# Every second block of a weight stream issued by GpSimd instead of SyncE, in an eight-core decoder block

### What is the reference?

```python
mod = silu(c) @ w_ada + b_ada
shift1, scale1, gate1, shift2, scale2, gate2 = split(mod, 6)
xn = rmsnorm(h, g_pre1) * (1 + scale1) + shift1
x_pool, q_lat, kv_lat, k_rope, gate_a, gate_b = split(xn @ w_in, ...)
y_pool = multiscale_pool(x_pool, w_pool_group, pool_scale) @ w_pool_o
y_mla = latent_attention(q_lat, kv_lat, k_rope, ...) @ w_mla_o
merged = sigmoid(gate_a) * y_pool + sigmoid(gate_b) * y_mla
h = h + gate1 * rmsnorm(merged @ w_out, g_post1)
xn2 = rmsnorm(h, g_pre2) * (1 + scale2) + shift2
# peer: 8 heads x top-16 of 128 x 128 experts; every token gathers 128 rows of
# expert_u and 128 of expert_v: sum over experts of gate * gelu(xn2 . u) * v
h = h + gate2 * rmsnorm(peer(xn2, ...), g_post2)
```

### What does the change do?

Blocks 16, 18, ..., 44 of the stream (15 of 50) are issued by GpSimd, between its last small work and its first gather, each after the same wait for its slot. They signal semaphores of their own, one for each slot, and a reader waits on the semaphore of the engine that issued its block. SyncE issues the other 35 in order.

```diff
+BY_POOL = range(2 * RING, len(STREAM) - KH * 2, 2)
...
+        s_ring_pool = [sem(f"block_loaded_by_pool{i}") for i in range(RING)]
...
         def ring_ready(kind, b):
             j = PLACE[kind, b]
-            return s_ring[j % RING], 16 * (j // RING + 1)
+            same = [i for i in range(j % RING, j + 1, RING) if (i in BY_POOL) == (j in BY_POOL)]
+            return (s_ring_pool if j in BY_POOL else s_ring)[j % RING], 16 * len(same)
...
         def _(sp):
             for j, (kind, b) in enumerate(STREAM):
+                if j in BY_POOL:
+                    continue
                 if j >= RING:
...
                 nc.gpsimd.tensor_copy(wr[:, :, :, i * ROPE:(i + 1) * ROPE], wq[:, :, :, NOPE:QK]).then_inc(s_wr, 1)
+
+            for j in BY_POOL:
+                k0, b0 = STREAM[j - RING]
+                pool.wait_ge(s_ada if k0 == "A" else s_wused, b0 + 1)
+                nc.gpsimd.dma_start(ring[:, j % RING, :, :], wstream[j, :, 0:BLOCK].rearrange("p (k n) -> p k n", k=4)
+                                    ).then_inc(s_ring_pool[j % RING], 16)
 
             for n in range(FULL):
```

More of the change, by code:

```diff
@@ L68 @@
 assert len(PLACE) == N_W + N_A
+BY_POOL = range(2 * RING, len(STREAM) - KH * 2, 2)
+assert all(STREAM[j] not in X_AFTER + LAT_AFTER + (TABLES_AFTER, ("W", W_QUERY - 1)) for j in BY_POOL)
 GAINS = (GATE1, SCALE2, GATE2)
```

### Where does the old version spend its time?

The page is one execution under the profiler, slowest core; times in us unless marked ns, Lnnn a source line. Parts: engine busy times, 40 slices in busy tenths (PEclk is TensorE's granted clock), DMA queues, the critical chain, the costliest instruction groups (busy, mean ns, idle before and its releaser), DMA issues.

```text
span 393.0 us, 3081 instructions; the slowest of 8 cores (390.2 to 393.0 us)
## 1 busy us (share of the span) xinstructions
PE 246.5 (63%) x969; PEld 95.9 (24%) x969; DVE 217.3 (55%) x438; ACT 105.9 (27%) x292; POOL 86.0 (22%) x92
## 2 busy tenths in 40 slices
PE   0528689999752973984427566574662555666963
PEld 0528585435210222442002001010100110000110
DVE  2779728878483213170398666973349733343352
ACT  1342203122300022232207222072220622222324
POOL 4024020000000000025114443136321253322500
PEclk9956688899985897799555855657555585555698
DMA  7999999999999999999999999999999999999991
GB/s 196 316 333 319 302 358 318 339 335 343 341 339 339 336 342 333 343 329 341 334 340 337 330 330 343 324 346 328 338 337 337 333 333 329 325 334 334 332 301 57
DMA packets 18133, 126.76 MB, mean 323 GB/s; under 512 B 2035, under 2 KB 2307, under 8 KB 3523
## 3 DMA queue, kind: packets, MB, share of 16 engines
q0 software_dynamic: 9648, 67.11, 50.7%
q1 hardware_dynamic: 8290, 59.30, 45.3%
q10 hardware_dynamic: 180, 0.16, 0.1%
HBM read 126.31 MB, written 0.26 MB: 322 GB/s over the span
## 4 chain that ended last, share of the span: by engine, by line
DMA 52%; PE 23%; DVE 13%; ACT 5%; issue 3%; POOL 2%; SPq 2%; POOLq 0%; DVEq 0%
DMA raw<-in_expert_uv,eidx 29%; PE bank L874 20%; DMA ring<-in_wstream 18%; DMA raw<-in_expert_uv,last_idx 5%; DVE mod L603 3%; DVE raw L851 2%; PE bank L924 2%; SPq L341 1%; POOL raw L407 1%; ACT wd L561 1%; POOL raw L417 1%; ACT L553 1%; ACT L539 1%; ACT wg L557 1%; DVE cand L819 1%
## 5 line engine op out<-in xcount | busy, mean ns | idle before, releaser
L874 PE MATMUL bank<-raw,wd 128*64 128x512 f32 x256 | 107.7, 953 | 87.1 <-ACT wd L561 84.3
L851 DVE SCALAR_TENSOR_TENSOR raw<-raw,xn2d 128x1024 f32<-128x1024 f32 x64 | 77.9, 1224 | 93.0 <-DMA raw<-in_expert_uv,eidx 89.8
L407 POOL DMA_INDIRECT raw<-in_expert_uv,eidx x61 | 65.4, 1072 | 236.9 <-DVE eidx L826 118.7
L603 DVE SCALAR_TENSOR_TENSOR mod<-ring,csm,mod 128x512 f32<-128x512 f32 (+1 forms) x64 | 66.0, 1031 | 10.8 <-DMA ring<-in_wstream 5.3
L874 PEld LDWEIGHTS bank<-raw,wd 128*64 128x64 f32 x256 | 19.2, 191 | 173.5 <-ACT wd L561 160.3
L553 ACT ACTIVATE gel<-actv 128x1 f32<-128x1 f32 x64 | 12.9, 201 | 136.3 <-DVE raw L851 136.3
L874 PE MATMUL bank<-ring,xw 128*64 128x512 f32 (+1 forms) x80 | 26.2, 695 | 1.2 <-DMA ring<-in_wstream 1.2
L561 ACT ACTIVATE wd<-keep,wg 128x64 f32<-128x64 f32 x64 | 22.2, 347 | 2.1
L557 ACT ACTIVATE wg<-gate,gel 128x1 f32<-128x1 f32 x64 | 18.8, 294 | 2.1
L874 PE MATMUL bank<-ring,xn2T 128*64 128x256 f32 x128 | 17.2, 430 | 0.7 <-ACT xn2T L521 0.7
L924 PE MATMUL bank<-latw,xa 128*128 128x160 f32 x64 | 13.4, 377 | 5.8 <-ACT xa L450 5.8
(11 more groups left out here) (192 smaller groups left out, 264.6 us busy)
## 6 DMA issues: line engine op xcount, KB each, us to landing
ring<-in_wstream SPq DMA_DIRECT2D x50, 1024.0 KB, 18.9
latw<-in_lat_w SPq DMA_DIRECT2D x2, 832.0 KB, 26.5
tab<-in_tab SPq DMA_DIRECT2D x1, 1571.5 KB, 37.2
xa<-in_xa SPq DMA_DIRECT2D x1, 1536.0 KB, 21.1
key_sb<-in_keys SPq DMA_DIRECT2D x1, 1024.0 KB, 24.9
raw<-in_expert_uv,eidx POOLq DMA_INDIRECT x61, 20.5
xa<-in_xa SPq DMA_DIRECT2D x1, 512.0 KB, 10.2
wkT<-in_k_upT SPq DMA_DIRECT2D x1, 256.0 KB, 34.5
```

The lines of the kernel that those rows point to most:

```text
L407: nc.gpsimd.indirect_dma_start(raw[:, n % NB].rearrange("p a d -> p (a d)"), None, expert_uv, index).then_inc(s_got[n % NB], 16)
L603: last = v.scalar_tensor_tensor(m, rows_in, csm[:, 2, k:k + 1], m, ALU.mult, ALU.add)
L851: v.scalar_tensor_tensor(raw[:, n % NB, 0, :], raw[:, n % NB, 0, :], 1.0, xn2d[:].rearrange("p e n -> p (e n)"), ALU.mult, ALU.mult, accum ...
L874: return nc.tensor.matmul(o, l, r, start=bool(first), stop=bool(last))
```

### How fast was the old version?

| what | before |
|---|---|
| time, median of 3 runs | 396.88 us (395.72 to 401.62) |
| the profiled execution: its time, its span on the slowest core | 395.39 us, 393.0 us |
| spans of the 8 cores | 390.2 to 393.0 us |
| busy: PE, DVE, ACT, POOL | 246.5, 217.3, 105.9, 86.0 us |
| first gather issued | 174.41 us |
| chain of waits: DMA, PE, DVE | 52%, 23%, 13% of the span |

### Faster or slower?

The kernel now needs 0.62% more time.

| | before | changed |
|---|---|---|
| median of 22 runs each | 396.46 us | 398.39 us |
| ratio, 95% interval | | 1.0062 (1.0049 to 1.0075) |
| the profiled execution: its time, its span on the slowest core | 395.39, 393.0 us | 399.56, 397.7 us |
| spans of the 8 cores, and their mean | 390.2 to 393.0, 391.9 us | 391.1 to 397.7, 394.6 us |
| first gather issued on the slowest core | 174.41 us | 179.59 us |

The change costs 0.6%, about 2.5 us by the ratio: small, but clear of the noise.

What follows compares the result with a forecast made beforehand. DMA transfers bound the kernel: 67.1 + 59.3 MB at 334 to 341 GB/s take 371 to 379 us, beside a start of some 10 us and a slow tail. Change 0 us, give or take 2: 396.8 us, range 393.5 to 401.0.

Steps and rivals of the forecast that it cites:

- the DMA engines bound the kernel, and no byte is removed: Nearly end to end: engines 90% busy or more in 38 of 40 slices; 15.7 MB only moves from q1 to GpSimd's queue.
- GpSimd has room for 15 issues: Before the first gather: GpSimd idles 118.67 us; at about 1 us each, the 15 issues fit seven times over.
- order can change: Two queues share the engines, so blocks may land out of order and the choice of experts may come later; 0 us expected.
- A delay below that costs nothing: When gathers begin, at 174.4 us, some 2.9 MB or 8.6 us of stream transfers remain; a shorter delay is free.
- The window that the prediction took for the moved blocks: Stretch where the moved blocks are issued and used: DMA share 1.00 at 341 GB/s.
- The change from stream to gathers: At 174.4 us: 8.6 us of transfers left as slack; earlier gathers gain nothing, as the engines are full.
- The prediction's way to a loss: Landing out of order delays experts some 17 us, engines run dry 8 to 9, about 405.5 us; slower by over 2%: 0.09.
- a queue that already has full engines behind it gains nothing from being fed earlier: SyncE's queue in the stream: no longer held up by every second block's slot, yet no gain.

### Why was the prediction wrong?

It forecast no change, 396.8 us. The kernel became 0.6% slower (ratio 1.0062, interval 1.0049 to 1.0075, 398.39 us), inside the stated range but not "0 us".

- **Right: the DMA engines bound the kernel, and no byte is removed.** The two queues carried 126.4 MB before and after, and the gathers ran at 332 to 334 GB/s in both.
- **Right: GpSimd has room for 15 issues.** They cost it 0.53 us each (forecast: about 1 us), and it still waited 26 us for its first gather's indices.
- **Right: order can change.** "A block wanted now may land after one wanted later" is what happened. On one core block 16, issued by GpSimd at 61.4 us, landed at 73.7; block 15, issued by SyncE at 46.8 behind seven others, landed at 82.2. TensorE wanted block 15 first.
- **Wrong, and the step that failed: "A delay below that costs nothing", that being 8.6 us.** That slack is the part of the stream that is left when the gathers begin; it looks at the end of the stream alone. The window that the prediction took for the moved blocks began at 107 us, but the first two were issued from 61 us on. The delay struck in the stream's middle. TensorE frees the slots, so when it waits 6 to 8 us for block 15, as on 6 of 8 cores, the issues behind those slots come as late, and just before 110 us only two blocks are under way. The rate fell to 267 to 332 GB/s in 107 to 120 us on 7 of 8 cores, where before it was 335 to 345. In 110 to 113 us the DMA engines of the slowest core were busy for 0.51 of the time, where it had been 0.99. The bytes missed in 91 to 144 us are worth 2.8 us on the mean of the cores, which is what the mean span grew by.
- **The change from stream to gathers itself held.** The prediction's way to a loss was engines that run dry there because the experts are chosen late. The gathers began 5.2 us later on the slowest core, but the DMA engines stay 90% busy or more around that time. They had run thin 70 us earlier.
- **Too short: "a queue that already has full engines behind it gains nothing from being fed earlier".** Nothing was gained, as it said. But "full" came from a ring of 8 slots, in which a few late frees leave two blocks under way.

**The main cause.** Blocks 16 and 18 go into an empty second queue while the first holds a backlog of about 30 us, and that queue takes half of the transfers (2.61 MB against 2.53 in 67 to 82 us). On the six cores that waited 6 to 8 us, block 16 landed ahead of blocks 14 and 15 and block 18 ahead of 15, and TensorE needs 14 and 15 first. It waits, frees slots late, and the ring nearly runs out of transfers. With these two blocks alone on GpSimd the kernel took 394.56 us against 391.05 (1.0083, with the whole change 1.0084 on that chip). With the other eleven from block 24 on and not these, it took 391.51 us (1.0008, 0.9981 to 1.0035). With the two issued by ScalarE instead, on another chip, it took 394.47 against 390.36 us (1.0089): it isn't GpSimd but the second queue. Holding GpSimd's first issue until block 15 had landed put TensorE's first matmuls on these weights back on time but made block 18 late, and cost no less (1.0130, 1.0071 to 1.0190). That any block that comes late to TensorE at this point does the harm fits all of these; what the eleven later blocks show is that being overtaken costs nothing measurable as long as the ring stays filled.

Open: after such a wait TensorE's granted clock is lower on some cores (with the two blocks alone 0.73 in 91 to 144 us on the slowest core, and 4.43 us for 16 matmuls that take 3.65 elsewhere), and with ScalarE issuing, three cores were late without waiting for a block. How the loss divides between wait and clock was not separated. Some 7 of the 18 GB/s that the cores missed are idle DMA engines; why busy ones moved 278 to 308 GB/s in 116 to 124 us, where it had been 331 to 346, isn't known. Blocks 20 and 22 were never tried alone.

### What carries over to other kernels?

One queue keeps a prefetch stream in the order of its use; a second issuer breaks that order just when the first queue has the deepest backlog, so before splitting a stream list what each block of the second queue will overtake and whether the in-order consumer needs that first. A kernel at 99% DMA can still lose time to the order of landing, because slots come free only as the consumer moves on: check the slack at every point where the ring could run empty, not only at the stream's end. If a stream must be split, start where the first queue's backlog is shorter: here from block 24 on (a block took 18 us to land on one core of the kernel before, where block 15 took 28), 11 blocks moved with no loss that the runs could show (1.0008, 0.9981 to 1.0035), and nothing won.

### What did the runs show of the hardware?

- A 1 MB block on an otherwise empty queue landed in 12.3 us (GpSimd) and 12.4 us (ScalarE), while the block last issued on SyncE's queue before it took 35.4 and 34.2 us. In the first 5 us GpSimd's queue moved nothing; in 67 to 82 us the two queues moved 2.61 and 2.53 MB, half each.
- To issue a 1 MB plain load costs GpSimd 0.53 us in most cases, an indirect gather of the same size 0.94 us.
- On core 7 of the changed kernel TensorE's mean granted clock was 0.50, its 1.2 GHz level, in 76 to 86 us, where it waited 7.47 us. It was 0.91 in the 10 us after, and 1.00 in the next.
